# Expert stage of a mixture-of-experts trunk: blocks of 32 tokens on four 32-column tiles instead of 64 tokens on two 64-column tiles

## The chip, the cores and the metric

The kernel runs on one core of a Trainium2 chip. A core has TensorE (matmuls; its weight loads are listed as PEld), VectorE (DVE), ScalarE (ACT), GpSimd (POOL), SyncE (SP, which issues DMAs here) and 16 DMA engines. Each compute engine has a sequencer of its own that runs branches, register steps, semaphore waits and register loads and hands the other instructions on; its records carry a q (PEldq is that of TensorE). The metric is device time of one launch in microseconds.

## The reference

One layer on 1040 rows (16 meta rows and 1024 tokens) of width 1024, float32:

```
h = h + concat(conformer_conv(a), short_conv(s)) @ w_out
hn = rms_norm(h)
group = top1(softmax(hn @ w_rg)); two experts = top2 of the 8 of that group
for each expert e, on its tokens:  y = (silu(x @ w_gate[e]) * (x @ w_up[e])) @ w_down[e]
h = h + weighted sum of a token's two y;   out = rms_norm(h)[16:]
```

There are 32 experts, w_gate and w_up are 1024 x 512, w_down is 512 x 1024, so 6.3 MB for each expert. With the inputs of the reference its router gives the experts these numbers of assignments (2048 in all):

```
58 160 75 64 71 34 146 72 12 21 16 18 29 11 32 5 47 125 26 62 42 121 35 20 78 84 161 72 91 113 16 131
```

Every expert gets its count rounded up to whole blocks, at least one. In blocks of 64 these are 50, in blocks of 32 they are 79:

```
64: 1 3 2 1 2 1 3 2 1 1 1 1 1 1 1 1 1 2 1 1 1 2 1 1 2 2 3 2 2 2 1 3
32: 2 5 3 2 3 2 5 3 1 1 1 1 1 1 1 1 2 4 1 2 2 4 2 1 3 3 6 3 3 4 1 5
```

## The kernel before

Projection, convolutions, output projection and routing take the time up to about 447 us. Tables made by VectorE then say for each slot (a block) which expert it has (slot_expert), in which of two landing buffers that expert's weights lie (slot_even), and the rows to gather and scatter (gidx, sidx).

The expert stage is written by hand for each engine, with semaphores between them. SyncE loads each expert's weights in 12 chunks of 512 KB (4 gate, 4 up, 4 down) into the landing buffer raw, which holds two experts. For every slot anew, ScalarE copies the gate chunks (gate_copy) and VectorE the up and down chunks (up_copy, down_copy) from raw, at an address held in a register, to the fixed tiles cur, from which TensorE reads.

TensorE's loop runs over slots s, and each trip does, in this order: the gate and up products of the next slot (gate_up(s+1)), in their middle the transposes of hid of this slot (turn_hid), then the transposes of the gathered rows of slot s+2 (turn_x), then the down products of this slot (down(s)). A slot of 64 tokens stands on 64 columns of the array: gate goes to PSUM partitions 0 to 63, up to 64 to 127, so two matmul instructions with 512 moving columns each form a pair on two column tiles (lines 1283 and 1284; down: 1294 and 1295). A slot has eight such pairs for gate and up and four for down. One fp32 instruction appears as two passes in the records.

Between them ScalarE applies silu (silu), VectorE multiplies (hidden, writes hid), ScalarE copies the transposed tiles (xt_copy, ht_copy) and writes the scaled result y_sb (y_copy), and GpSimd gathers rows to x_g (gather) and scatters y_sb to y_rows (scatter). hid of slot s+1 is made from the one PSUM bank that the gate_up of slot s+2 writes, so gate_up waits for hid.

Of the kernel before, what the change touches and what calls it, by code (L numbers as in the profile page):

```python
# [25 lines left out]
P = 128  # L26
# [21 lines left out]
TOK = 64  # L48
# [4 lines left out]
NTHR = SEQ // TOK - 1  # L53
MAX_LAST = NE + MAXB - 2
SLOTS = MAX_LAST + 4
EPS = 1e-6
HD = D // 2
# [29 lines left out]
def trunk(nc, x, meta, w_in, chan, g_mix, w_out, g_ffn, w_rt, b_rt, w_gate, w_up, w_down, g_fin, out):  # L87
# [64 lines left out]
    thr = r("thr", [P, NTHR, NE])  # L152
# [6 lines left out]
    more = r("more", [P, NTHR, NE])  # L159
# [22 lines left out]
    count = r("count", [P, NE])  # L182
    nblk = r("nblk", [P, NE])
# [12 lines left out]
    cur = [at(f"cur{c}", [P, D], F32, R1 + NC * D * 4 + 4 * D * c if c < 4 else R2 + 4 * D * (c - 4)) for c in range(NC)]  # L196
    xt = at("xt", [P, 4, P], F32, R2 + 4 * D * (NC - 4))
    r = Bump(R4, ST)
    hid = r("hid", [P, F])
    sil = r("sil", [P, F])  # L200
    ht = r("ht", [P, KF, TOK])
    y_sb = r("y_sb", [P, HD])
    x_g = r("x_g", [P, HD])
    g_fin_b = r("g_fin_b", [P, D])

# [16 lines left out]
    upper = r("upper", [P, 1])  # L222
    gidx = r("gidx", [P, SLOTS], I32)
    sidx = r("sidx", [P, SLOTS], I32)
    wgt = r("wgt", [P, SLOTS])
    gidx_cur = r("gidx_cur", [P, 1], I32)
    sidx_cur = r("sidx_cur", [P, 1], I32)
    slot_expert = r("slot_expert", [1, SLOTS], I32)
    slot_even = r("slot_even", [1, SLOTS], I32)
    expert_last = r("expert_last", [1, NE], I32)  # L230

# [62 lines left out]
    up_in = sem("up_in")  # L294
    down_in = sem("down_in")
# [3 lines left out]
    idx_ok = sem("idx_ok")  # L299
    xg_zero = sem("xg_zero")  # L300
    gathered = sem("gathered")
# [7 lines left out]
    y_out = sem("y_out")  # L309
# [39 lines left out]
    def _(sp):  # L349
# [32 lines left out]
        def load_chunk(e, c, even):  # L382

            if c < GUC:
                src, q = (w_up if c % 2 else w_gate), c // 2
            else:
                src, q = w_down, c - GUC
            if isinstance(e, int):
                ap = src[e]
            else:  # L390
                ap = src[bass.ds(e, 1)].rearrange("a r f -> (a r) f")
            if c < GUC:
                ap = ap.rearrange("(h p k) f -> h p (k f)", h=2, k=4)[q // 2][:, (q % 2) * D:(q % 2 + 1) * D]
            else:
                ap = ap.rearrange("(p k) f -> p (k f)", k=KF)[:, q * D:(q + 1) * D]
# [30 lines left out]
        def load_gate_up(e, even):  # L426
# [5 lines left out]
        def load_down(e, even):  # L432
            slot = last_slot(e - 2)
# [4 lines left out]
        load_gate_up(2, 1)  # L438
        with sp.Fori(0, (NE - 4) // 2) as i:
            load_gate_up(2 * i + 3, 0)  # L440
            load_down(2 * i + 2, 1)
            load_gate_up(2 * i + 4, 1)
            load_down(2 * i + 3, 0)
        load_gate_up(NE - 1, 0)
        load_down(NE - 2, 1)
        load_down(NE - 1, 0)

        last = sp.value_load(expert_last[0:1, NE - 1:NE], min_val=NE - 1, max_val=MAX_LAST)
        sp.dma_start(g_fin_b[:], g_fin.partition_broadcast(P)).then_inc(g3_in, 16)
        sp.wait_ge(y_out, last * 16 + 16)  # L450
# [11 lines left out]
    def _(pool):  # L462
# [27 lines left out]
        own.step(nc.gpsimd.memset(upper[0:TOK, :], 0.0))  # L490
        own.step(nc.gpsimd.memset(upper[TOK:P, :], 1.0))
        nc.gpsimd.tensor_copy(ones_r[:], ones[:]).then_inc(rconsts, 1)
        nc.gpsimd.tensor_copy(tri_r[:], tri[:]).then_inc(rconsts, 1)
        for ap, pattern, base, cm in (
                (iota_r[:], [[0, 2], [1, TOK]], 0, 0), (iota_s[:], [[1, SLOTS]], 0, 0), (part[:], [[0, 1]], 0, 1),
                (rev[:], [[-1, NEG]], NEG, 0), (thr[:], [[TOK, NTHR], [0, NE]], TOK, 0),
# [19 lines left out]
        def gather(g, copies):  # L516

            if not isinstance(g, int) or g:
                pool.wait_ge(xt_done, g)
            nc.gpsimd.tensor_copy(gidx_cur[:], column(gidx, g)).then_inc(idx_ok, 1)  # L520
            pool.wait_ge(idx_ok, copies)
            nc.gpsimd.indirect_dma_start(  # L522
                out=x_g[:], out_offset=None, in_=hn_rows.rearrange("t (h c) -> (t h) c", h=2),
                in_offset=bass.IndirectOffsetOnAxis(ap=gidx_cur[:, 0:1].bitcast(U32), axis=0),
                bounds_check=g + 2 * SEQ - 1, oob_is_err=False).then_inc(gathered, 16)

        def scatter(g, copies):

            if not isinstance(g, int) or g:
                pool.wait_ge(y_out, g * 16)  # L530
            nc.gpsimd.tensor_copy(sidx_cur[:], column(sidx, g)).then_inc(idx_ok, 1)
            pool.wait_ge(idx_ok, copies)
            pool.wait_ge(y_ev, g + 1)
            nc.gpsimd.indirect_dma_start(  # L534
                out=y_rows.rearrange("t (h c) -> (t h) c", h=2),
                out_offset=bass.IndirectOffsetOnAxis(ap=sidx_cur[:, 0:1].bitcast(U32), axis=0),
                in_=y_sb[:], in_offset=None,
                bounds_check=g + 4 * SEQ - 1, oob_is_err=False).then_inc(y_out, 16)

        for g in range(3):
            gather(g, g + 1)
        pool.wait_ge(tables, 1)
        last = pool.value_load(expert_last[0:1, NE - 1:NE], min_val=NE - 1, max_val=MAX_LAST)
        gather(3, 4)
        scatter(0, 5)
        with pool.Fori(1, MAX_LAST + 1) as i:
            with pool.If(i < last):
                gather(i + 3, 2 * i + 4)
                scatter(i, 2 * i + 5)  # L550
            with pool.Else():
                with pool.If(i < last + 1):
                    scatter(i, 2 * i + 4)
# [3 lines left out]
    def _(act):  # L557
# [149 lines left out]
        def gate_copy(g, q, e, even):  # L707
# [4 lines left out]
            nc.scalar.copy(cur[2 * q][:], raw_chunk(even, 2 * q)).then_inc(gate_in, 1)  # L712

        def xt_copy(count):
            act.wait_ge(xt_done, count)
            nc.scalar.copy(xt[:], split8(ps[:, 4, :])).then_inc(xt_copied, 1)

        def silu(count):
            act.wait_ge(gu_used, count)
            nc.scalar.activation(sil[TOK:P, :], ps[0:TOK, 0, :], ACT.Silu).then_inc(sil_done, 1)  # L720

        def ht_copy(s):

            act.wait_ge(ht_done, s + 1)
            nc.scalar.copy(ht[:], split8(ps[:, 6, :])[:, :, TOK:P]).then_inc(ht_copied, 1)  # L725

        def y_copy(s, copies):

            act.wait_ge(down_used, s * DNC + DNC)
            act.wait_ge(idx_ok, copies)  # L730
            nc.scalar.activation(y_sb[:], ps[:, 2, :], ACT.Copy, scale=wgt[:, bass.ds(s, 1)]).then_inc(y_ev, 1)  # L731
# [3 lines left out]
        gate_copy(0, 0, 0, 1)  # L735
        gate_copy(0, 1, 0, 1)
        act.wait_ge(tables, 1)
        gate_copy(0, 2, 0, 1)
        gate_copy(0, 3, 0, 1)
# [6 lines left out]
        xt_copy(1)  # L746
        after = expert_of(1)
        for q in range(NQ):
            gate_copy(1, q, *after)
        silu(NQ)  # L750
        xt_copy(2)
        with act.Fori(0, MAX_LAST + 1) as s:
            with act.If(s < last):

                after = expert_of(s + 2)
                for q in range(NQ):
                    if q == 2:
                        ht_copy(s)
                    gate_copy(s + 2, q, *after)
                silu(s * NQ + 2 * NQ)  # L760
                xt_copy(s + 3)
                y_copy(s, 2 * s + 5)
            with act.Else():
                with act.If(s < last + 1):
                    ht_copy(s)
                    y_copy(s, 2 * s + 4)
# [11 lines left out]
    def _(dve):  # L778
# [175 lines left out]
        dve.wait_ge(rconsts, 8)  # L954
# [79 lines left out]
        step(v.tensor_scalar(expert_last[:], s_end[0:1, :], -1.0, None, ALU.add))  # L1034

# [3 lines left out]
        step(v.tensor_scalar(sidx[:], sid[:], 2.0, upper[:], ALU.mult, ALU.add))  # L1039
        v.tensor_scalar(gidx[:], gid[:], 2.0, upper[:], ALU.mult, ALU.add).then_inc(gidx_ready, 1)  # L1040
# [7 lines left out]
        def up_copy(g, q, e, even):  # L1048
# [3 lines left out]
            v.tensor_copy(cur[2 * q + 1][:], raw_chunk(even, 2 * q + 1)).then_inc(up_in, 1)  # L1052

        def down_copy(g, c, e, even):
# [3 lines left out]
            v.tensor_copy(cur[GUC + c][:], raw_chunk(even, GUC + c)).then_inc(down_in, 1)  # L1058

        def hidden(g):  # L1060
# [3 lines left out]
            else:  # L1064
                dve.wait_ge(xg_zero, 2)
            v.tensor_tensor(hid[TOK:P, :], ps[TOK:P, 0, :], sil[TOK:P, :], ALU.mult).then_inc(hid_done, 1)  # L1066

        for q in range(NQ):
# [11 lines left out]
        for q in range(NQ):  # L1080
            up_copy(1, q, *after)
        hidden(0)
        with dve.Fori(0, MAX_LAST + 1) as s:
            with dve.If(s < last):
                after = expert_of(s + 2)
                for q in range(NQ):
                    up_copy(s + 2, q, *after)
                hidden(s + 1)
                now = expert_of(s + 1)
# [257 lines left out]
```

## Time and profile before

| | |
|---|---|
| time before, median of 3 runs | 1139.78 us (1137.3 to 1140.59) |
| the profiled execution | 1140.55 us, span 1138.6 us |
| mean granted TensorE clock | 0.938 of full |
| TensorE busy | 996.3 us, 88% of the span |
| VectorE busy | 645.4 us, 57% |
| ScalarE busy | 446.4 us, 39% |
| GpSimd busy | 213.3 us, 19% |
| read from HBM | 248.30 MB |
| first and last y_sb copy | 487.8 and 1094.1 us |

The span runs from the first to the last instruction of the profiled execution. Busy time of an engine is the time in which one of its instructions ran; matmuls are pipelined and two tiles overlap, so the sum over instructions is more than the busy time. The DMA share is the mean busy share of the 16 DMA engines.

### The profile page before, as it was taken

What the parts mean: (1) busy time and instruction counts of PE and PEld (TensorE: products, weight loads), DVE (VectorE), ACT (ScalarE), POOL (GpSimd) and SP (SyncE); (2) the same over time, 40 slices, a digit from 0 to 9 for tenths busy, and PEclk for the clock granted to TensorE, in tenths of its full rate; (3) what the DMA queues carried; (4) which work ended last, traced back from release to release, by engine and by line L of the source; (5) the groups of instructions that cost most, each with busy time, mean ns of one, the idle gap of its engine ahead of it and who ended that gap; (6) DMA issues with size and microseconds to landing.
All of it is one profiled execution on the core that took longest, in us unless ns stands there. A gap on an engine that the chain in (4) does not pass through costs nothing.

```text
span 1138.6 us, 19970 instructions
## 1 busy us (share of the span) xinstructions
PE 996.3 (88%) x4951; PEld 577.7 (51%) x4951; DVE 645.4 (57%) x843; ACT 446.4 (39%) x616; POOL 213.3 (19%) x255
## 2 busy tenths in 40 slices
PE   5999999995599962799999999879989999999930
PEld 4999999992388861233333333323333333333310
DVE  6398898888732237255455454435445555545538
ACT  6412121003522220355545554344455455555533
POOL 1512222102500002022121221212122212212210
PEclk9999999997799975799999999999999999999975
DMA  7711100001522254268967999999999976688047
GB/s 254 255 56 37 55 18 0 19 1 55 188 109 74 74 174 152 108 255 341 368 265 274 402 415 415 416 417 416 417 418 419 406 296 243 253 283 321 19 160 292
DMA packets 76211, 260.12 MB, mean 228 GB/s; under 512 B 12660, under 2 KB 12788, under 8 KB 76192
## 3 DMA queue, kind: packets, MB, share of 16 engines
q1 hardware_dynamic: 68032, 243.08, 55.7%
q0 software_dynamic: 8160, 16.80, 4.0%
q8 instruction: 10, 0.16, 0.1%
q14 instruction: 9, 0.07, 0.0%
HBM read 248.30 MB, written 21.50 MB: 237 GB/s over the span
## 4 chain that ended last, share of the span: by engine, by line
PE 65%; DMA 21%; DVE 8%; issue 2%; SPq 2%; ACT 1%; DVEq 1%; ACTq 0%; POOL 0%; POOLq 0%
PE ps L1283 20%; PE ps L1294 10%; DMA raw<-in_w_gate 10%; PE ps L1117 9%; PE ps L1119 9%; PE ps L1118 9%; DMA raw<-in_w_up 5%; DMA raw<-in_w_down 4%; PE ps L1261 2%; PE ps L1267 2%; PE ps L1219 2%; DVE mix L829 1%; PE ps L1126 1%; SPq L398 1%; DMA x_g<-hn_rows,gidx_cur 1%
## 5 line engine op out<-in xcount | busy, mean ns | idle before, releaser
L1283 PE MATMUL ps<-cur,xt 128*64 128x512 f32 x800 | 372.9, 610 | 20.1 <-DVE hid L1066 19.4
L1284 PE MATMUL ps<-cur,xt 128*64 128x512 f32 x800 | 373.1, 611 | 0.0
L712 ACT COPY cur<-raw 128x1024 f32 (+1 forms) x204 | 213.4, 1047 | 243.0 <-PE ps L1284 162.7
L1052 DVE COPY cur<-raw 128x1024 f32 (+1 forms) x204 | 146.5, 725 | 222.2 <-PE ps L1284 141.8
L1283 PEld LDWEIGHTS ps<-cur,xt 128*64 128x64 f32 x800 | 107.0, 140 | 233.5 <-issue 226.4
L1294 PE MATMUL ps<-cur,ht 128*64 128x512 f32 x400 | 182.4, 599 | 3.1 <-ACT ht L725 3.1
L1295 PE MATMUL ps<-cur,ht 128*64 128x512 f32 x400 | 182.4, 599 | 0.0
L829 DVE SCALAR_TENSOR_TENSOR mix<-a_buf,chan_sb,mix 128x1024 f32 x120 | 167.9, 1399 | 16.8 <-DVE mix L827 0.2
L1058 DVE COPY cur<-raw 128x1024 f32 (+1 forms) x200 | 127.8, 690 | 72.8 <-PE ps L1295 38.6
L1117 PE MATMUL ps<-xn_hi,wi_hi 128*128 128x346 f32 (+1 forms) x480 | 155.1, 323 | 0.6 <-DVE xn_lo L799 0.6
L1119 PE MATMUL ps<-xn_hi,wi_lo 128*128 128x346 f32 (+1 forms) x480 | 154.7, 322 | 0.0
L1118 PE MATMUL ps<-xn_lo,wi_hi 128*128 128x346 f32 (+1 forms) x480 | 154.7, 322 | 0.0
L1284 PEld LDWEIGHTS ps<-cur,xt 128*64 128x64 f32 x800 | 107.3, 140 | 0.0
L1294 PEld LDWEIGHTS ps<-cur,ht 128*64 128x64 f32 x400 | 50.6, 136 | 94.9 <-issue 87.8
L1117 PEld LDWEIGHTS ps<-xn_hi,wi_hi 128*128 128x128 f32 x480 | 90.7, 189 | 0.9 <-DVE xn_lo L799 0.9
L1119 PEld LDWEIGHTS ps<-xn_hi,wi_lo 128*128 128x128 f32 x480 | 90.8, 189 | 0.0
L1118 PEld LDWEIGHTS ps<-xn_lo,wi_hi 128*128 128x128 f32 x480 | 90.7, 189 | 0.0
L534 POOL DMA_INDIRECT y_rows<-y_sb,sidx_cur x50 | 55.4, 1109 | 153.1 <-ACT y_sb L731 153.1
L473 POOL TENSOR_TENSOR wi_lo<-stage,wi_hi 128x1024 fp32r<-128x1024 f32 x20 | 52.8, 2641 | 151.0 <-ACT wi_hi L589 150.9
L731 ACT ACTIVATE y_sb<-ps,wgt 128x512 f32<-128x512 f32 x50 | 34.5, 690 | 91.9 <-PE ps L1295 91.9
L520 POOL COPY gidx_cur<-gidx 128x1 int32 (+1 forms) x52 | 10.1, 194 | 319.8 <-PE ps L1261 317.6
L522 POOL DMA_INDIRECT x_g<-hn_rows,gidx_cur x52 | 60.2, 1158 | 41.7 <-POOL gidx_cur L520 40.9
(170 smaller groups left out, 981.8 us busy)
## 6 DMA issues: line engine op xcount, KB each, us to landing
raw<-in_w_gate SPq DMA_DIRECT2D x128, 512.0 KB, 12.8
raw<-in_w_up SPq DMA_DIRECT2D x128, 512.0 KB, 14.3
raw<-in_w_down SPq DMA_DIRECT2D x128, 512.0 KB, 14.6
stage<-in_w_in SPq DMA_DIRECT2D x20, 512.0 KB, 4.3
ys<-y_rows SPq DMA_DIRECT2D x16, 512.0 KB, 9.9
x_in<-in_x SPq DMA_DIRECT2D x8, 512.0 KB, 4.6
stage<-in_w_out SPq DMA_DIRECT2D x8, 512.0 KB, 10.1
x_res<-in_x SPq DMA_DIRECT2D x8, 512.0 KB, 4.2
```

The lines of the kernel that those rows point to most:

```text
L522: nc.gpsimd.indirect_dma_start(out=x_g[:], out_offset=None, in_=hn_rows.rearrange("t (h c) -> (t h) c", h=2), in_offset=bass.IndirectOffse ...
L712: nc.scalar.copy(cur[2 * q][:], raw_chunk(even, 2 * q)).then_inc(gate_in, 1)
L829: ins = v.scalar_tensor_tensor(out=y, in0=src, scalar=const(k), in1=y, op0=ALU.mult, op1=ALU.add)
L1052: v.tensor_copy(cur[2 * q + 1][:], raw_chunk(even, 2 * q + 1)).then_inc(up_in, 1)
L1058: v.tensor_copy(cur[GUC + c][:], raw_chunk(even, GUC + c)).then_inc(down_in, 1)
L1117: mm(o, s_hi, m_hi_, start=start, stop=False)
L1118: mm(o, s_hi, m_lo_, start=False, stop=False)
L1119: return mm(o, s_lo, m_hi_, start=False, stop=stop)
L1283: mm(ps[0:TOK, 0, :], x_k, cur[2 * q][:, cols], start=start, stop=stop)
L1284: ins = mm(ps[TOK:P, 0, :], x_k, cur[2 * q + 1][:, cols], start=start, stop=stop)
L1294: mm(ps[0:TOK, 2, :], ht[:, c, :], cur[GUC + c][:, 0:HD], start=c == 0, stop=c == DNC - 1)
L1295: mm(ps[TOK:P, 2, :], ht[:, c, :], cur[GUC + c][:, HD:D], start=c == 0, stop=c == DNC - 1).then_inc(down_used, 1)
```

## The change

A slot has 32 tokens. Four matmul instructions with 256 moving columns each form a group on four 32-column tiles: the first half of the gate columns on PSUM partitions 0 to 31, the second half on 32 to 63, the two halves of up above them. The first half of gate is no longer copied: TensorE reads it from raw at a register address (gate_of), for which it loads slot_even into a register for every slot. ScalarE copies only the other half of the gate chunks and takes over the fourth up chunk from VectorE. x_g, xt, y_sb, the index tiles and the PSUM bank of gate and up are now double; the loops are unrolled by two; the transposes of hid and of x stand together in the middle of gate_up; gate chunks in raw are free when TensorE has used them (gu_used), and SyncE loads one expert after the other instead of the down chunks of one behind the gate and up chunks of the next. The count of blocks is made by an addition and a shift instead of comparisons with thr. The number of slots in the tables goes from 66 to 100.

```diff
-TOK = 64
+TOK = 32
...
-            nc.scalar.copy(cur[2 * q][:], raw_chunk(even, 2 * q)).then_inc(gate_in, 1)
+            nc.scalar.copy(gate_cur[q][:], raw_chunk(even, 2 * q).rearrange("p (j f) -> p j f", j=2)[:, :, HF:F]).then_inc(gate_in, 1)
+        def up3_copy(g, e, even):
+            if not isinstance(g, int) or g:
+                act.wait_ge(gu_used, g * NQ)
+            act.wait_ge(st_full[2 * NQ - 1], e * 16 + 16)
+            nc.scalar.copy(up_cur[NQ - 1][:], raw_chunk(even, 2 * NQ - 1)).then_inc(up3_in, 1)
...
+                    gate_copy(s + 2, 0, *after)
+                    gate_copy(s + 2, 1, *after)
+                    ht_copy(s)
+                    xt_copy(s + 2, par)
+                    gate_copy(s + 2, 2, *after)
+                    silu(s + 1, 1 - par)
+                    gate_copy(s + 2, 3, *after)
+                    up3_copy(s + 2, *after)
+                    y_copy(s, par)
...
+        def load_expert(e, even):
             slot = last_slot(e - 2)
             for c in range(GUC):
-                sp.wait_ge(up_in if c % 2 else gate_in, slot * NQ + c // 2 + 1)
+                q = c // 2
+                if c % 2 == 0:
+                    sp.wait_ge(gu_used, slot * NQ + q + 1)
+                elif q < NQ - 1:
+                    sp.wait_ge(up_in, slot * (NQ - 1) + q + 1)
+                else:
+                    sp.wait_ge(up3_in, slot + 1)
                 load_chunk(e, c, even)
...
+        def gate_of(even, q, j):
+            if isinstance(even, int):
+                return raw_chunk(even, 2 * q)[:, F * j:F * j + HF]
+            return raw[:, bass.ds(even * (ST // 4) + 2 * q * D + F * j, HF)]
...
-                    mm(ps[0:TOK, 0, :], x_k, cur[2 * q][:, cols], start=start, stop=stop)
-                    ins = mm(ps[TOK:P, 0, :], x_k, cur[2 * q + 1][:, cols], start=start, stop=stop)
+                    mm(ps[32:64, par, 0:HF], x_k, gate_cur[q][:, j, :], start=start, stop=stop)
+                    mm(ps[64:96, par, 0:HF], x_k, up_cur[q][:, F * j:F * j + HF], start=start, stop=stop)
+                    mm(ps[96:P, par, 0:HF], x_k, up_cur[q][:, F * j + HF:F * j + F], start=start, stop=stop)
+                    ins = mm(ps[0:32, par, 0:HF], x_k, gate_of(even, q, j), start=start, stop=stop)
                 ins.then_inc(gu_used, 1)
-                if q == 1 and middle is not None:
-                    turn_hid(middle)
+                if q == 1:
+                    turns()
...
+                    gate_up(s + 1, 1 - par, pe.value_load(slot_even[0:1, bass.ds(s + 1, 1)], min_val=0, max_val=1), turns)
                     down(s)
```

Before, TensorE's program at the head of the loop over slots, up to the transposes of hid, is this (MATMUL with its tiles and moving size, a branch, and register steps and waits of the sequencer as REGISTER_ALU and ISA):

```order
L1303 COMPARE_AND_BRANCH
L1272 REGISTER_ALU
L1274 REGISTER_ALU
L1276 ISA
L1283 MATMUL ps<-cur_122,xt 64x512
L1284 MATMUL ps<-cur_123,xt 64x512
L1283 MATMUL ps<-cur_122,xt 64x512
L1284 MATMUL ps<-cur_123,xt 64x512
L1276 REGISTER_ALU
```

At the same place it is now this, with the load of slot_even and a register step before each read of raw:

```order
L1336 COMPARE_AND_BRANCH
L1342 ISA
L1342 TENSOR_LOAD slot_even
L1342 ISA x2
L1301 REGISTER_ALU
L1303 REGISTER_ALU
L1305 ISA
L1311 MATMUL ps<-gate_cur_121,xt_134 32x256
L1312 MATMUL ps<-up_cur_125,xt_134 32x256
L1313 MATMUL ps<-up_cur_125,xt_134 32x256
L1314 ISA
L1314 MATMUL ps<-raw,xt_134 32x256
```

So four more sequencer steps, one of them a load, stand between the branch and the first matmul of a slot, and one more in each group. Before, the end of TensorE's trip was this:

```order
L1293 REGISTER_ALU
L1294 MATMUL ps<-cur_133,ht 64x512
L1295 MATMUL ps<-cur_133,ht 64x512
L1303 UNCONDITIONAL_BRANCH
```

and now it is this, with four shorter instructions in the place of two:

```order
L1323 REGISTER_ALU
L1325 MATMUL ps<-down_cur_132,ht 32x256 x4
L1336 UNCONDITIONAL_BRANCH
```

## Rows read from the trace of the kernel before

**Rows 1.** The page: the span, and busy time of TensorE.
```profile
span 1138.6 us, 19970 instructions
...
PE 996.3 (88%) x4951; PEld 577.7 (51%) x4951; DVE 645.4 (57%) x843; ACT 446.4 (39%) x616; POOL 213.3 (19%) x255
```

**Rows 2.** Sums by stretch: busy time of each engine, PEclk, DMA share, GB/s.
```profile
560.00:600.00 40.00, 40.00 (x190) 14.77 (x188) 21.14 (x31) 21.48 (x28) 8.40 (x13) 1.00 0.73 289
...
720.00:760.00 40.00, 34.35 (x146) 12.59 (x144) 15.97 (x23) 13.91 (x18) 7.41 (x9) 0.91 1.03 415
```

**Rows 3.** Timeline of ScalarE, one block: start, duration, engine, line, idle before.
```profile
595.46 0.69 ACT L731 ACTIVATE y_sb<-ps,wgt 128x512 f32<-128x512 f32 x1 [2.08 <-PE ps L1295]
597.49 1.05 ACT L712 COPY cur<-raw 128x1024 f32 x1 [1.33 <-PE ps L1284]
...
604.75 0.58 ACT L716 COPY xt<-ps 128x512 f32<-128x512 f32 x1
607.42 0.69 ACT L731 ACTIVATE y_sb<-ps,wgt 128x512 f32<-128x512 f32 x1 [2.09 <-PE ps L1295]
```

**Rows 4.** Timeline of TensorE around turn_x in the same block.
```profile
601.91 0.59 PE L1283 MATMUL ps<-cur,xt 128*64 128x512 f32 x1
601.92 0.59 PE L1284 MATMUL ps<-cur,xt 128*64 128x512 f32 x1
602.34 0.59 PE L1283 MATMUL ps<-cur,xt 128*64 128x512 f32 x1
...
603.55 0.64 PE L1294 MATMUL ps<-cur,ht 128*64 128x512 f32 x1
```

**Rows 5.** Timeline of ScalarE, 690 to 765 us: first gate copies of two experts.
```profile
708.82 1.04 ACT L712 COPY cur<-raw 128x1024 f32 x1 [4.79 <-DMA raw<-in_w_gate]
...
724.60 1.04 ACT L712 COPY cur<-raw 128x1024 f32 x1 [5.11 <-DMA raw<-in_w_gate]
```

**Rows 6.** Instructions that write y_sb (min/median/max ns, first and last start); TensorE's timeline at the stage's start.
```profile
L731 ACT ACTIVATE y_sb<-ps,wgt x50: 687/690/695, 487.8 to 1094.1; 128x512 f32<-128x512 f32 x50
...
460.41 1.11 PE L1283 MATMUL ps<-cur,xt 128*64 128x512 f32 x1 [0.67 <-ACT xt L716]
...
473.73 0.61 PE L1283 MATMUL ps<-cur,xt 128*64 128x512 f32 x1 [3.38 <-DVE hid L1066]
```

**Rows 7.** TensorE's first down matmul of a block; its sequencer by line, 591.5 to 594.2.
```profile
591.59 0.64 PE L1294 MATMUL ps<-cur,ht 128*64 128x512 f32 x1
...
L1303 PEldq COMPARE_BRANCH  x2: 83/126/169, 591.6 to 592.3; - x2
...
L1274 PEldq ALU_OP  x1: 32/32/32, 593.4 to 593.4; - x1
...
L1276 PEldq ALU_OP  x1: 32/32/32, 593.8 to 593.8; - x1
...
L1298 PEldq TENSOR_LOAD <-expert_last x1: 489/489/489, 447.0 to 447.0; - x1
...
L1298 PEldq SEQ_ASSERT  x1: 32/32/32, 447.7 to 447.7; - x1
```

**Rows 8.** Timeline of VectorE and of GpSimd, one block.
```profile
592.80 0.69 DVE L1066 TENSOR_TENSOR hid<-ps,sil 64x512 f32<-64x512 f32 x1 [0.97 <-ACT sil L720]
594.55 2.50 DVE L1058 COPY cur<-raw 128x1024 f32 x4 [1.05 <-PE ps L1295]
597.63 0.87 DVE L1052 COPY cur<-raw 128x1024 f32 x1 [0.58 <-issue]
...
596.97 1.03 POOL L534 DMA_INDIRECT y_rows<-y_sb,sidx_cur  x1 [2.92 <-ACT y_sb L731]
```

**Rows 9.** Timeline of GpSimd: a gather; then landing of all gathers to x_g.
```profile
592.80 1.05 POOL L522 DMA_INDIRECT x_g<-hn_rows,gidx_cur  x1 [0.80 <-POOL gidx_cur L520]
...
DMA to landing us min/median/max: 2.2/5.9/11.2
```

**Rows 10.** Timeline of VectorE while the tables are made.
```profile
438.39 0.70 DVE L1030 TENSOR_TENSOR val_s<-one_s,wk_lo 128x528 fp32r<-128x528 f32 x1
```

More of the change, by code:

```diff
@@ L221, in trunk @@
     unread = r("unread", [P, 1])
[L222 to L227, printed above, removed]
+    quarter_of = r("quarter_of", [P, 1])
+    gidx_cur = [r(f"gidx_cur{i}", [P, 1], I32) for i in range(2)]
+    sidx_cur = [r(f"sidx_cur{i}", [P, 1], I32) for i in range(2)]
     slot_expert = r("slot_expert", [1, SLOTS], I32)
@@ L436, in load_down @@
                 load_chunk(e, c, even)
[L438 to L448, printed above, removed]
+        with sp.Fori(0, (NE - 2) // 2) as i:
+            load_expert(2 * i + 2, 1)
+            load_expert(2 * i + 3, 0)
         sp.dma_start(g_fin_b[:], g_fin.partition_broadcast(P)).then_inc(g3_in, 16)
-        sp.wait_ge(y_out, last * 16 + 16)
+        rounds = [sp.value_load(ends[0:1, i:i + 1], min_val=16, max_val=16 * SLOTS) for i in range(2)]
+        for i in range(2):
+            sp.wait_ge(y_out[i], rounds[i])
         for t in range(NT):
@@ L489, in _ @@
                                          pattern=[[1, P]], channel_multiplier=-1))
-        own.step(nc.gpsimd.memset(upper[0:TOK, :], 0.0))
-        own.step(nc.gpsimd.memset(upper[TOK:P, :], 1.0))
+        for n in range(4):
+            own.step(nc.gpsimd.memset(quarter_of[n * TOK:(n + 1) * TOK, :], float(n)))
         nc.gpsimd.tensor_copy(ones_r[:], ones[:]).then_inc(rconsts, 1)
@@ L534, in scatter @@
+        def scatter(s, par, before):
+            if before is not None:
+                pool.wait_ge(y_out[par], before * 16)
+            nc.gpsimd.tensor_copy(sidx_cur[par][:], column(sidx, s)).then_inc(si_ok, 1)
+            pool.wait_ge(si_ok, s + 1)
+            pool.wait_ge(y_ev, s + 1)
             nc.gpsimd.indirect_dma_start(
-                out=y_rows.rearrange("t (h c) -> (t h) c", h=2),
-                out_offset=bass.IndirectOffsetOnAxis(ap=sidx_cur[:, 0:1].bitcast(U32), axis=0),
@@ L543, in _ @@
         pool.wait_ge(tables, 1)
         last = pool.value_load(expert_last[0:1, NE - 1:NE], min_val=NE - 1, max_val=MAX_LAST)
[L545 to L553, printed above, removed]
+        for s in range(2):
+            gather(s + 3, 1 - s)
+            scatter(s, s, None)
@@ L556, in _ @@
+        with pool.Fori(1, PAIRS) as i:
+            for par in range(2):
+                with pool.If(2 * i + par < last):
+                    gather(2 * i + par + 3, 1 - par)
+                    scatter(2 * i + par, par, i)
+                with pool.Else():
+                    with pool.If(2 * i + par < last + 1):
+                        scatter(2 * i + par, par, i)
     @block.scalar
@@ L1034, in _ @@
         step(v.tensor_scalar(expert_last[:], s_end[0:1, :], -1.0, None, ALU.add))
+        for i in range(2):
+            step(v.tensor_scalar(ends[0:1, i:i + 1], s_end[0:1, NE - 1:NE], float(1 - i), None, ALU.add))
+        step(v.tensor_scalar(ends[:], ends[:], 1, None, ALU.arith_shift_right))
+        step(v.tensor_scalar(ends[:], ends[:], 16.0, None, ALU.mult))
         dve.wait_ge(inv_out, 1)
@@ L1079, in _ @@
         after = expert_of(1)
-        for q in range(NQ):
+        for q in range(NQ - 1):
             up_copy(1, q, *after)
[L1082 to L1089, printed above, removed]
-                for c in range(DNC):
-                    down_copy(s + 1, c, *now)
+        hidden(0, 0)
+        with dve.Fori(0, PAIRS) as i:
+            for par in range(2):
+                s = 2 * i + par
+                with dve.If(s < last):
+                    after = expert_of(s + 2)
+                    for q in range(NQ - 1):
+                        up_copy(s + 2, q, *after)
+                    hidden(s + 1, 1 - par)
+                    now = expert_of(s + 1)
+                    for c in range(DNC):
+                        down_copy(s + 1, c, *now)
         def f_out(t):
```

234 lines of the change are left out of this document (120 added, 114 removed).

## The prediction

> **What bounds the kernel now.** I read the page first, then the sums by stretch, then the order of work inside one block on each engine, the sequencer's own records, and last the ends of the expert stage. The page gives TensorE 88% of the span [rows 1]; the stage of the experts is more than half of it. The sums by stretch show two regimes. From 560 to 600 us TensorE is busy 40.00 of 40 us and the DMA share is 0.73; from 720 to 760 TensorE has 34.35 us and the DMA share is 1.03 [rows 2]. So blocks are bound by TensorE, except where experts of one block follow each other and the weights (6.3 MB each) are the bound.
>
> In the TensorE regime one block takes 11.96 us, the distance of two y_sb copies, 595.46 and 607.42 [rows 3]. It is made of twelve pairs of matmul instructions (eight gate/up, four down) and two stretches of transposes. One instruction leaves two passes in the records. Passes start 0.43 us apart (601.91, 602.34), the two column tiles 0.01 us apart, and the next pair of instructions comes after 0.86 us. The four transposes and their switch take the rest of 602.34+0.43 to 603.55, about 0.8 us [rows 4]. 12 x 0.857 + 2 x 0.84 = 11.96 us. In the weight regime the first gate copy of an expert comes at 708.82 and the next expert's at 724.60: 15.8 us for an expert; I use 15.9 [rows 5]. The first y_sb copy is at 487.8, the last at 1094.1: 606.3 us, which is 48 x 11.96 + 5.2 for the last block + 27 us of waiting for weights [rows 6].
>
> **The change on TensorE.** The routing gives 50 blocks of 64 tokens (the x50 of y_sb [rows 6]) and 79 of 32. A group is now four instructions of 256 columns on four tiles. If four tiles run side by side as two do, a group takes half of 0.857 us, 0.43 us. A block has eight gate/up groups and four down groups: 5.14 us; the four transposes now stand in one stretch, 0.84 us. Sum: 5.98 us.
>
> What is added is the sequencer. How far it runs ahead can be read: the branch behind the last of the eight down instructions (L1303) is recorded at 591.6, and the first of these eight starts at 591.59 [rows 7]. So eight instructions can be queued. Before, eight were four pairs, 3.4 us of work; now they are two groups, 0.86 us. Behind the last down instruction the sequencer needs: the branches of loop and If, from 591.6 to the second one at 592.3 and a step behind it, 0.8 us, or about 0.5 between the two halves of the unrolled loop, mean 0.65; the load of slot_even, which TensorE did not have inside its loop, by its one load before the stage 0.49 us, and 447.0 to 447.7 = 0.7 us to the end of the check behind it; and the register and wait steps before the first matmuls, 0.4 us from L1274 at 593.4 to the step of L1276 behind them at 593.8 [rows 7]. Together 1.75 us, of which 0.86 lies under queued work: 0.9 us open, and 0.2 us from issue to start. Bounds: 0 if the load overlaps and the queue is deeper for short instructions, 1.6 us if the load also waits for the array to finish. I take 1.1, so **7.1 us a block on TensorE**. The eight register steps before the raw reads fall inside groups of 0.43 us and cost nothing as long as steps stay near 0.03 us [rows 7].
>
> Here a rule bears on the term. The Trainium skill, "TensorE: Matmul & The Clock Gate", gives TensorE a queue of 64 entries in the table at its head. If that meant 64 instructions the open time would be 0 and the first rival below would be the result; the branch record shows eight of these fp32 instructions.
>
> **The change on ScalarE.** From the y_sb copy to the next block's first gate copy it takes 2.03 us (595.46 to 597.49), nearly all of it branches and two loads [rows 3]; this stays. Then four half gate copies; the nearest row for 512 columns is the xt copy, 0.58 us: 2.35. One full up copy, 1.05. xt, silu and ht have half the columns or less: 0.4, 0.4 and 0.25, estimated from the same row. Sum 6.5 us, under 7.1. **On VectorE**: hid to the first down copy 1.75 us (592.80 to 594.55), four copies in 2.50, so starts 0.60 apart and 1.8 us to the last start, 1.3 us from there to the up copy at 597.63, which takes 0.87, two more at 0.62 [rows 8]. Sum 6.95 us. **On GpSimd**, counted from a block's first matmul: y_sb copy at 6.1, scatter 1.5 later (595.46 to 596.97) and 1.03 long [rows 3, 8], index copy and wait 1.0, landing 5.9 in the median [rows 9]: 15.5 us, shorter by 0.2 as the y_sb copy is. Its turn comes two blocks on, at 2 x 7.1 + 2.1 = 16.3: hidden, with 1 us to spare.
>
> **The stage.** 77 x 7.1 = 547 us, + 2.9 for the last block (down alone), + waits for weights. Experts 8 to 14 with one block each need 15.9 instead of 7.1: 7 x 8.8 = 62 us. Experts 16, 19, 20, 22 with two blocks (14.2) lack 1.7 each: 7; the ends of such runs about 3. Sum 622 us against 606.3: **+15.3 us**. That is where the gain goes: the work on TensorE falls from 598 to 472 us (79 x 5.98), but 87 us of it are given to the sequencer and 45 more to weights that cannot come faster.
>
> **Start.** First matmul 460.41, first y_sb copy 487.8: 27.4 us, in which the second gate_up waits 3.38 us for hid (one PSUM bank) and the first runs partly at half clock [rows 6]. After: gate_up at half then full clock 5.6, transposes 0.5, two quarters 1.7, the rest of the silu path (table load included) 0.6, transposes 0.84, two quarters 1.7, down 1.7, copy start 0.4: 13.1 us. **-14 us**. **Tables.** Slots go from 66 to 100; eight operations of 528 columns at 0.70 us grow to 800, +0.35 each, +2.8 [rows 10]; one comparison and one sum of 480 columns, about as long by that row, give way to two short ones, about -1; the matmuls behind them stay nearly as long: **+2 us**. **Packets.** Gathers and scatters move the same bytes in 1 KB pieces, twice as many: 0 to +10 us where weights bound, I take +1.
>
> Sum: 15.3 - 14 + 2 + 1 = +4.3 us on 1140.55 us (span 1138.6 us [rows 1] and 2 around it), that execution being 0.8 above the median of 1139.78: 1144 us.
>
> **Rivals.**
> (1) The forecast: TensorE's open time of about 1.1 us a block, 1144 us (1134 to 1156). 0.38.
> (2) The other side: the sequencer's gap is hidden. Then VectorE is the bound, 6.95 us, or 6.8 if its first up copy takes 0.69 like the others: 0.15 to 0.3 less in each of the 55 blocks not bound by weights, 8 to 17 us, 1131 us. For it speaks that the 0.49 us load is the first of its kind on TensorE and may be slower than later ones; it decides from an open time under 0.95 us. 0.22.
> (3) Four tiles run less than four abreast. At 20% over, a group takes 0.515 us, twelve groups +1.0 us, a block 7.9, with 55 to 60 blocks counting: +44 us, 1188 us. Against it: two tiles lose nothing at all [rows 4]. For it: no row shows four. 0.18. The Trainium skill ("TensorE: Matmul & The Clock Gate", Part 3) measures 2.38 times for three column tiles of 32, 0.79 of full; with that a group would take 0.54 us, a block 8.4, and the run about 1200 us.
> (4) Small packets and late gathers: landing has a maximum of 11.2 us [rows 9]; if saturated queues make it the rule, every block under load takes 8 to 9 us: +15 us, 1158 us. 0.12.
> (5) The change does not do what it says: tiles run two by two. A group takes 0.86, a block over 11 us: 1400 us. 0.03.
> (6) All waits overlap and ScalarE's 6.5 us is the bound: 1105 us. 0.07.
>
> **Chances.** From no change a measurement can tell about 0.3% (3.4 us). Faster: (2), (6) and a fifth of (1): 0.36. Same: the middle of (1): 0.14. Slower: 0.50. The range leaves out (5), half of (6) and the upper part of (3): 1110 to 1195 us; the likeliest case alone 1134 to 1156.
>
> **What the profile after would show.** Passes of four tiles starting 0.21 us apart (else (3) or (5)); TensorE idle of about 1 us before the first gate_up matmul of each block, released by nothing ("issue") or its own sequencer, and 6.9 to 7.3 us between y_sb copies where experts have several blocks; a load of slot_even on TensorE's sequencer of 0.3 to 0.5 us; 15.9 us a block for experts 8 to 14 with DMA share near 1; the first y_sb copy about 12 us earlier. The prediction is wrong if the idle time is under 0.5 or over 1.6 us, if groups take over 0.45 us, or if the clock, which is full while TensorE is always busy, is granted at half in the stretches with 1 us gaps; the first block at half clock shows what that costs, 1.11 against 0.59 us for a pass [rows 4, 6].

## The result and the profile after

The changed kernel takes 1149.06 us (median of 5 runs, 1146.86 to 1151.58), the kernel before 1138.47 us (5 runs). The ratio is 1.0095, 95% interval 1.0083 to 1.0108: about 1% slower. The profiled execution has a span of 1147.0 us against 1138.6.

The page of the changed kernel: span, and busy time of TensorE. Against [rows 1] TensorE is busy 80 us less, and the run is 8 us longer.

```profile
span 1147.0 us, 34251 instructions
...
PE 915.8 (80%) x10049; PEld 664.4 (58%) x10050; DVE 742.6 (65%) x1028; ACT 491.4 (43%) x928; POOL 338.0 (29%) x373
```

Sums by stretch of the changed kernel (columns as in [rows 2]):

```profile
560.00:600.00 40.00, 36.19 (x560) 21.76 (x556) 28.17 (x45) 25.36 (x50) 18.13 (x24) 1.00 0.81 320
720.00:760.00 40.00, 23.79 (x317) 12.68 (x306) 16.26 (x28) 15.85 (x30) 8.78 (x13) 0.83 1.03 417
```

TensorE, always busy there before, now has 3.8 us of idle time in 40. In the second stretch the weights bound both kernels (DMA share 1.03), and TensorE's work, now smaller, only leaves more idle time.

Instructions on y_sb in the changed kernel, then three of them in ScalarE's timeline:

```profile
L744 ACT ACTIVATE y_sb<-ps,wgt x79: 463/467/477, 469.3 to 1101.9; 128x256 f32<-128x256 f32 x79
```

```profile
590.49 0.47 ACT L744 ACTIVATE y_sb<-ps,wgt 128x256 f32<-128x256 f32 x1
...
597.37 0.47 ACT L744 ACTIVATE y_sb<-ps,wgt 128x256 f32<-128x256 f32 x1
...
603.75 0.47 ACT L744 ACTIVATE y_sb<-ps,wgt 128x256 f32<-128x256 f32 x1
```

The first y_sb copy comes 18.5 us earlier than in [rows 6], the expert stage (first to last copy) takes 632.6 us where it took 606.3 (+26.3), and what follows the last copy takes 45.1 for 44.5 us: -18.5 + 26.3 + 0.6 = +8.4 us, the difference of the spans. A slot takes 6.4 and 6.9 us in turn, 6.65 in the mean.

TensorE's timeline around the head of a slot in the changed kernel: passes of the four tiles, a down product (the view ends at 603 us, so 20 of its 32 passes are counted), and the next slot's first matmul.

```profile
597.47 0.38 PE L1311 MATMUL ps<-gate_cur,xt 128*32 128x256 f32 x1
...
597.59 0.38 PE L1314 MATMUL ps<-raw,xt 128*32 x1
597.68 0.38 PE L1311 MATMUL ps<-gate_cur,xt 128*32 128x256 f32 x1
...
597.90 0.38 PE L1311 MATMUL ps<-gate_cur,xt 128*32 128x256 f32 x1
```

```profile
601.62 1.26 PE L1325 MATMUL ps<-down_cur,ht 128*32 128x256 f32 x20
```

```profile
603.99 0.40 PE L1311 MATMUL ps<-gate_cur,xt 128*32 128x256 f32 x1 [0.46 <-issue]
```

The four tiles start within 0.12 us, and the next pass comes after 0.21 to 0.22 us: a group takes 0.43 us, half of the pair in [rows 4]. TensorE's sequencer between the down product at 601.62 and that matmul at 603.99:

```profile
L1336 PEldq COMPARE_BRANCH  x2: 68/118/169, 602.1 to 602.8; - x2
...
L1342 PEldq FUSED_REGOPS  x2: 46/98/151, 603.0 to 603.4; - x2
L1342 PEldq TENSOR_LOAD <-slot_even x1: 298/298/298, 603.1 to 603.1; - x1
L1342 PEldq SEQ_ASSERT  x1: 18/18/18, 603.6 to 603.6; - x1
```

From the branch behind the last down instruction (602.1) to the first matmul (603.99) it works for 1.9 us without a wait. The eight passes of the down product end at 601.62 + 8 x 0.216 = 603.35, so 0.65 us are open (0.46 in the profile's idle time, as a pass is drawn longer than the distance to the next). The other half of the unrolled loop has no branch back, and its slots are 0.45 us shorter: 0.2 us open.

Waits of TensorE from 470 to 1100 us in the changed kernel (who waited, for whom, us in total, times, longest). These rows are the key to the result:

```profile
PE ps L1325 <- ACT ht L738: 55.1, 15, 7.9
PE ps L1286 <- DMA x_g<-hn_rows,gidx_cur: 36.7, 22, 3.9
PE ps L1311 <- issue: 17.3, 35, 1.8
```

The first row is weights that come late (their copies stand ahead of ht on ScalarE). The second is new: TensorE stands 22 times, for 36.7 us, before the transposes of gathered rows. One of them, in the timelines of GpSimd and of TensorE:

```profile
498.46 1.14 POOL L539 DMA_INDIRECT y_rows<-y_sb,sidx_cur  x1 [2.52 <-ACT y_sb L744]
499.60 0.54 POOL L525 COPY gidx_cur<-gidx 128x1 int32 x1
500.93 1.46 POOL L527 DMA_INDIRECT x_g<-hn_rows,gidx_cur  x1 [0.80 <-POOL gidx_cur L525]
```

```profile
507.71 0.50 PE L1286 MATMUL ps<-ident,x_g 128*128 128x128 f32 x2 [1.48 <-DMA x_g<-hn_rows,gidx_cur]
```

The gather issued at 500.93 stands behind the scatter of 498.46, and that behind the y_sb copy of 497.1. It is used at 507.71, 6.8 us after its issue, and lands just then; 5.9 us was the median before [rows 9]. TensorE had come for it 1.48 us sooner, 5.3 us after the issue, and where nothing holds a slot up it comes after 5.2 us. The 22 late gathers are used 5.6 to 7.5 us after their issue. Most of these waits fall in slots in which gate_up goes over to a new expert, when SyncE issues the next weights.

The start of the stage, TensorE's timeline in the kernel before and in the changed one:

```profile
458.60 1.13 PE L1261 MATMUL ps<-ident,x_g 128*128 128x128 f32 x4 [13.18 <-DMA x_g<-hn_rows,gidx_cur]
```

```profile
455.06 0.70 PE L1286 MATMUL ps<-ident,x_g 128*128 128x128 f32 x2 [8.84 <-DMA x_g<-hn_rows,gidx_cur]
...
456.23 0.64 PE L1311 MATMUL ps<-gate_cur,xt 128*32 128x256 f32 x1 [0.46 <-ACT xt L729]
```

The gathered rows of the first slot, half as many bytes, are there 3.5 us earlier (that the bytes are the reason no run shows). From the first gate_up matmul to the first y_sb copy it takes 13.1 us instead of 27.4.

### The profile page after: what moved, and what is told of

Same layout as the page of the kernel before. It is cut to its first block, busy times and chain, and to the rows that moved or that the text cites. A ratio compares the mean times of both kernels' runs of the same rounds, so it can differ in the third digit from the quotient of the medians.

```text
span 1147.0 us, 34251 instructions
## 1 busy us (share of the span) xinstructions
PE 915.8 (80%) x10049; PEld 664.4 (58%) x10050; DVE 742.6 (65%) x1028; ACT 491.4 (43%) x928; POOL 338.0 (29%) x373
## 4 chain that ended last, share of the span: by engine, by line
PE 52%; DMA 27%; DVE 8%; issue 6%; ACT 3%; POOL 1%; POOLq 1%; ACTq 0%; SPq 0%; DVEq 0%
DMA raw<-in_w_up 16%; PE ps L1311 11%; DMA x_g<-hn_rows,gidx_cur 10%; PE ps L1142 9%; PE ps L1144 9%; PE ps L1143 9%; PE ps L1325 5%; PE ps L1314 2%; PE ps L1286 1%; DVE mix L848 1%; PE ps L1151 1%; PE ps L1244 1%; PE ps L1292 1%; ACT up_cur L725 1%; DVE ys L1122 1%
## 5 line engine op out<-in xcount | busy, mean ns | idle before, releaser
L1311 PE MATMUL ps<-gate_cur,xt 128*32 128x256 f32 x1264 | 312.7, 391 | 20.9 <-issue 17.7
L1313 PE MATMUL ps<-up_cur,xt 128*32 128x256 f32 x1264 | 313.2, 392 | 0.0
L1312 PE MATMUL ps<-up_cur,xt 128*32 128x256 f32 x1264 | 313.1, 392 | 0.0
L1314 PE MATMUL ps<-raw,xt 128*32 (+1 forms) x1264 | 313.1, 391 | 0.0
L719 ACT COPY gate_cur<-raw 128x512 f32 (+1 forms) x320 | 191.5, 618 | 226.4 <-PE ps L1314 128.4
L1081 DVE COPY down_cur<-raw 128x1024 f32 (+1 forms) x316 | 209.4, 726 | 90.9 <-PE ps L1325 72.5
L1075 DVE COPY up_cur<-raw 128x1024 f32 (+1 forms) x240 | 161.2, 712 | 138.7 <-DMA raw<-in_w_up 83.4
L1325 PE MATMUL ps<-down_cur,ht 128*32 128x256 f32 x2528 | 164.1, 403 | 55.2 <-ACT ht L738 55.1
L1311 PEld LDWEIGHTS ps<-gate_cur,xt 128*32 128x32 f32 x1264 | 129.3, 112 | 123.2 <-issue 60.2
L1314 PEld LDWEIGHTS ps<-raw,xt 128*32 128x32 f32 x1264 | 129.3, 112 | 13.5 <-issue 4.4
L1312 PEld LDWEIGHTS ps<-up_cur,xt 128*32 128x32 f32 x1264 | 129.4, 112 | 0.0
L1313 PEld LDWEIGHTS ps<-up_cur,xt 128*32 128x32 f32 x1264 | 129.4, 112 | 0.0
```

What stands on the lines that cost most here:

```text
L719: nc.scalar.copy(gate_cur[q][:], raw_chunk(even, 2 * q).rearrange("p (j f) -> p j f", j=2)[:, :, HF:F]).then_inc(gate_in, 1)
L1075: v.tensor_copy(up_cur[q][:], raw_chunk(even, 2 * q + 1)).then_inc(up_in, 1)
L1081: v.tensor_copy(down_cur[c][:], raw_chunk(even, GUC + c)).then_inc(down_in, 1)
L1311: mm(ps[32:64, par, 0:HF], x_k, gate_cur[q][:, j, :], start=start, stop=stop)
L1312: mm(ps[64:96, par, 0:HF], x_k, up_cur[q][:, F * j:F * j + HF], start=start, stop=stop)
L1313: mm(ps[96:P, par, 0:HF], x_k, up_cur[q][:, F * j + HF:F * j + F], start=start, stop=stop)
```

## The experiments

Two theories of where the expected gain went were set against each other first: that TensorE's wait for gathers is a matter of the order of work on GpSimd, and that it only shows waiting for weights under another name. Then, which engine sets the 6.65 us of a slot. Ratios are to the kernel before.

### The gather ahead of the scatter

```diff
-                    gather(2 * i + par + 3, 1 - par)
-                    scatter(2 * i + par, par, i)
+                    scatter_index(2 * i + par, par, i)
+                    gather(2 * i + par + 4, par)
+                    scatter(2 * i + par, par)
```

scatter_index is the part of scatter that writes sidx_cur and releases the y_sb copy; it stands first, so that this copy doesn't wait for the gather.

> The changed kernel, in which GpSimd issues a slot's gather before it waits for the y_sb of the slot four earlier, not behind that scatter; only the order on GpSimd changes. Theory A, the late gathers are a matter of GpSimd's order: a gather issued behind a scatter has 7 us to land and under weight traffic needs as much; the gather is now issued 3 us or more earlier, the waits of TensorE for x_g (36.7 us in 22 places) go to under 5 us, and the time falls by 25 to 35 us, to 1114 to 1124 us. Theory B, the weights bound the stage and the late gathers only show where TensorE waits: the waits for x_g turn into waits for weights and the time stays within 1144 to 1150 us.

1112.81 us, ratio 0.9779 (0.9760 to 0.9798): 36 us less than the changed kernel. Its waits of TensorE, 470 to 1100 us:

```profile
PE ps L1330 <- ACT ht L743: 65.3, 17, 9.0
PE ps L1316 <- issue: 15.6, 34, 0.7
```

The row of x_g is gone; that of late weights grows by 10 us. Slots still take 6.4 and 6.9 us. Theory A holds, with a gain slightly above its range. A gather is now issued a whole slot earlier, not 3 us: the one of 567.01 us is used at 578.44, 11.4 us later. Theory B is out.

### Almost no weight traffic

```diff
-            sp.dma_start(raw_chunk(even, c), ap).then_inc(st_full[c], 16)
+            if isinstance(e, int):
+                sp.dma_start(raw_chunk(even, c), ap).then_inc(st_full[c], 16)
+            else:
+                sp.dma_start(raw_chunk(even, c)[:, 0:8], ap[:, 0:8]).then_inc(st_full[c], 16)
```

> The changed kernel, in which from the third expert on each weight chunk is a transfer of 8 columns of 1024, so that almost no weight traffic is left; the output is not the reference's, the weights of the first two experts are used again. Theory A (late gathers come from weight traffic together with GpSimd's order): gathers land in 3 us, no wait for x_g is left, and every slot takes 6.4 or 6.9 us: 77 x 6.65 + 4 = 516 us from first to last y_sb copy in place of 632.6, so about 1032 us for the run. Theory C (gathers are late by their own length): waits for x_g stay near 37 us and the stage is at 550 us.

1035.22 us in one run. The waits of TensorE, 470 to 1100 us:

```profile
PE ps L1314 <- issue: 17.2, 37, 0.6
PE ps L1328 <- ACT ht L741: 5.9, 6, 1.9
...
PE ps L1289 <- DMA x_g<-hn_rows,gidx_cur: 0.2, 1, 0.2
```

Without weight traffic the gathers are in time, in their old place behind the scatter. So it takes both, a busy DMA and the late issue. The first y_sb copy is at 470.6 and the last at 990.1: the stage takes 519.5 us. Of the 113 us to the changed kernel's 632.6, 37 are late gathers; the other 76, by difference, go with the weights.

### One more load on TensorE

```diff
+                    pe.value_load(slot_even[0:1, bass.ds(s + 2, 1)], min_val=0, max_val=1)
                     gate_up(s + 1, 1 - par, pe.value_load(slot_even[0:1, bass.ds(s + 1, 1)], min_val=0, max_val=1), turns)
```

> The changed kernel with a second load of slot_even into a register of TensorE at the head of every slot, its value unused. Theory P, TensorE's sequencer sets the block: the load and its steps take 0.6 to 0.75 us more, nothing of it covered; in about 34 of the 56 slots not bound by weights it adds in full, in those that wait for a gather not: +20 to +27 us, 1170 to 1176 us, slots of 7.0 and 7.5 us. Theory V, VectorE sets the block and TensorE has room: +0 to +5 us.

1164.83 us, ratio 1.0242 (1.0222 to 1.0262): 16 us more than the changed kernel. Slots take 7.1 and 7.4 us (6.4 and 6.9 before). Waits of TensorE:

```profile
PE ps L1311 <- issue: 61.7, 66, 1.4
...
PE ps L1286 <- DMA x_g<-hn_rows,gidx_cur: 14.6, 16, 2.7
```

The load is paid in full at the head of a slot (0.6 us a slot, 44 us more of "issue"), and 22 us of it come back where TensorE had waited for a gather anyway. Theory P names the mechanism. The two rows would leave 22 us, inside its 20 to 27; 16 were measured, and where the other 6 went is not shown.

### The load of slot_even moved

```diff
-                    gate_up(s + 1, 1 - par, pe.value_load(slot_even[0:1, bass.ds(s + 1, 1)], min_val=0, max_val=1), turns)
+                    gate_up(s + 1, 1 - par, pe.snap(even_reg, min_val=0, max_val=1), turns)
+                    pe.reg_load(even_reg, slot_even[0:1, bass.ds(s + 2, 1)])
                     down(s)
```

> The changed kernel, in which TensorE loads slot_even for the next slot ahead of its down products, where its queue is full, not at the head of the slot. Theory P, TensorE's sequencer sets the block: 0.65 us of steps leave the head, of which 0.22 us was open in one half of the unrolled loop and 0.65 us in the other, so slots take 6.2 and 6.3 us: 34 slots x 0.4 = -13 us, 1136 us. Theory V, VectorE sets the block (its loop of 6.4 and 6.9 us has no wait in it): 6.4 and 6.9 us as they are, 1147 to 1150 us, though TensorE's idle time now ends with a wait.

1148.61 us, ratio 1.0092 (1.0071 to 1.0113), the time of the changed kernel. By the time alone Theory V would stand. The trace says otherwise. Two y_sb copies in ScalarE's timeline, and the waits of TensorE:

```profile
1083.04 0.47 ACT L744 ACTIVATE y_sb<-ps,wgt 128x256 f32<-128x256 f32 x1
1089.03 0.47 ACT L744 ACTIVATE y_sb<-ps,wgt 128x256 f32<-128x256 f32 x1
```

```profile
PE ps L1286 <- DMA x_g<-hn_rows,gidx_cur: 62.2, 24, 5.2
PE ps L1325 <- ACT ht L738: 54.7, 11, 7.9
PE ps L1311 <- issue: 2.1, 1, 2.1
```

Slots take 6.0 us now, TensorE's open time at the head is gone, and VectorE keeps up. But the time is given back. The wait for gathers rises from 36.7 to 62.2 us, as shorter slots leave them less time to land. And the clock is granted lower: 0.889 to 0.899 in the mean of the four runs, where the changed kernel had 0.911 to 0.919. The sums from 780 to 820 us, first in the changed kernel, then here:

```profile
780.00:820.00 40.00, 34.82 (x544) 20.43 (x540) 25.70 (x41) 23.93 (x47) 16.66 (x20) 1.00 0.89 347
```

```profile
780.00:820.00 40.00, 34.13 (x475) 18.38 (x468) 24.55 (x40) 21.60 (x44) 16.13 (x19) 0.83 0.84 325
```

TensorE is busy for as long and gets through 475 passes for 544; here it had waited 2.8 and 3.1 us for two gathers in that stretch. How much of the time each of the two takes back no run separates. So Theory P is right on the slot, and wrong on the time. VectorE's loop without visible waits at 6.4 and 6.9 us had looked like a bound; it followed TensorE. The edit does one thing more than move the load: the check of the loaded value, 0.3 us of steps behind it, is gone from the trace. Whether the load would stay hidden at its new place with the check no run shows.

### Both edits together

> The changed kernel with both edits: the gather issued ahead of the scatter, and TensorE's load of slot_even ahead of the down products. Theory P' (TensorE's sequencer sets the slot, and what the moved load gains alone is taken back by later gathers): slots of 6.0 us with no wait for x_g. Against the kernel with the gather moved, 0.65 us in some 50 slots not bound by weights is 33 us, of which weights take back about 10: 1090 us (1080 to 1100). Theory V' (the moved load is worth nothing, its equal time alone was no coincidence): 1110 to 1115 us.

1084.58 us, ratio 0.9533 (0.9508 to 0.9558). Two y_sb copies, and the waits of TensorE, 470 to 1100 us:

```profile
1021.23 0.47 ACT L749 ACTIVATE y_sb<-ps,wgt 128x256 f32<-128x256 f32 x1
1027.23 0.47 ACT L749 ACTIVATE y_sb<-ps,wgt 128x256 f32<-128x256 f32 x1
```

```profile
PE ps L1330 <- ACT ht L743: 66.0, 18, 7.6
PE ps L1316 <- ACT up_cur L730: 6.8, 7, 1.5
```

The moved load, worth nothing alone, is worth 28 us once the gathers are early; what is left to wait for is mostly weights (4.5 us of other waits stand behind these two rows). From 500 to 540 us TensorE is busy 40.00 of 40 us. This is Theory P', and the fastest form found: 54 us under the kernel before and 64 under the changed one.

### VectorE's loads taken out as well

```diff
-                    now = expert_of(s + 1)
+                    now = dve.snap(kept[0], min_val=0, max_val=NE - 1), dve.snap(kept[1], min_val=0, max_val=1)
...
+                    for reg, value in zip(kept, after):
+                        dve.reg_mov(reg, value)
```

> As the kernel with both edits, and VectorE keeps expert and buffer of the next slot in registers, so that its two loads (0.3 us each with 0.4 us of steps) ahead of the down copies are gone, 1.3 us of its sequencer a slot. If TensorE alone sets the slot at 6.0 us: no change, within 3 us of the kernel with both edits. If VectorE, with 6.0 us of copies, hid and steps, is level with it: slots of 5.9 us and 4 to 6 us less.

1084.17 us, ratio 0.9525 (0.9499 to 0.9552): no change to the kernel with both edits. VectorE isn't the bound at 6.0 us a slot.

### Both edits, almost no weight traffic

> The kernel with both edits, in which from the third expert on each weight chunk is a transfer of 8 columns; output not the reference's. What the engines alone need: slots of 6.0 us throughout, 77 x 6.0 + 4 = 466 us from first to last y_sb copy, 985 us for the run. The difference to the kernel with both edits is the price of the weights, about 105 us. If 6.0 us came only with late gathers in between (a queue of work built up while TensorE waited), it shows 6.3 us or more: 1010 us.

994.74 us in one run. The row of y_sb:

```profile
L752 ACT ACTIVATE y_sb<-ps,wgt x79: 461/467/474, 470.2 to 948.9; 128x256 f32<-128x256 f32 x79
```

The stage takes 478.7 us, with slots of 6.0 us throughout but for six around the experts of one slot each, which take 7.5 to 8.6; that is the 12 us over the expected 466, and no run tells why they do (12 small transfers for each slot are still issued there). So 6.0 us is what the engines alone need, and weights still cost the kernel with both edits 566 - 479 = 87 us.

### The raw read undone

```diff
-    gate_cur = [r(f"gate_cur{q}", [P, 2, HF]) for q in range(NQ)]
+    gate_cur = [r(f"gate_cur{q}", [P, 2, F]) for q in range(NQ)]
...
-            nc.scalar.copy(gate_cur[q][:], raw_chunk(even, 2 * q).rearrange("p (j f) -> p j f", j=2)[:, :, HF:F]).then_inc(gate_in, 1)
+            nc.scalar.copy(gate_cur[q][:], raw_chunk(even, 2 * q).rearrange("p (j f) -> p j f", j=2)).then_inc(gate_in, 1)
...
-                    ins = mm(ps[0:32, par, 0:HF], x_k, gate_of(even, q, j), start=start, stop=stop)
+                    ins = mm(ps[0:32, par, 0:HF], x_k, gate_cur[q][:, j, 0:HF], start=start, stop=stop)
...
-                    gate_up(s + 1, 1 - par, pe.value_load(slot_even[0:1, bass.ds(s + 1, 1)], min_val=0, max_val=1), turns)
+                    gate_up(s + 1, 1 - par, None, turns)
```

> The changed kernel with one part undone: ScalarE copies the gate chunks whole, 1.05 us for 0.58, and TensorE reads both gate halves from the copy at fixed addresses, with no load of slot_even. Theory S (ScalarE has 0.5 to 0.7 us of room in a slot and now needs 1.9 us more): slots of 7.7 us set by ScalarE, 1165 to 1185 us. Theory R (the raw read costs what it saves, since it brings the load to TensorE): slots of 6.4 us or less, 1149 us or less.

1173.40 us, ratio 1.0299 (1.0277 to 1.0321). The time is inside Theory S's range, and the mean slot outside the stretch bound by weights is its 7.7 us, but not because ScalarE sets it: the slots lie between 6.1 and 11.4, and the first row of TensorE's waits shows why.

```profile
PE ps L1285 <- DMA x_g<-hn_rows,gidx_cur: 70.7, 28, 6.3
```

To tell ScalarE's part from that of the gathers, the same was done to the kernel with the early gather:

> The kernel with the gather moved ahead of the scatter, and the gate chunks copied whole by ScalarE, no raw read and no load of slot_even on TensorE. The gate-copied kernel took 1173 us, but with 70.7 us of waits for x_g in place of 36.7; this run takes these waits out. Theory S (ScalarE sets the slot there): slots of 7.0 us in the mean against 6.65, so 15 to 20 us more than the 1112.8 us of the kernel with the gather moved: 1125 to 1135 us. Theory G (ScalarE is hidden and the 24 us of the gate-copied kernel were late gathers alone, set off by a later y_sb): slots of 6.3 us or less, 1100 to 1113 us.

1105.23 us, ratio 0.9700 (0.9673 to 0.9726), 8 us less than with the raw read (1112.81), with slots of 6.2 and 6.4 us. ScalarE's timeline in it:

```profile
921.40 0.47 ACT L748 ACTIVATE y_sb<-ps,wgt 128x256 f32<-128x256 f32 x1
921.84 1.99 ACT L723 COPY gate_cur<-raw 128x1024 f32 x2
...
927.54 0.47 ACT L748 ACTIVATE y_sb<-ps,wgt 128x256 f32<-128x256 f32 x1
928.27 2.00 ACT L723 COPY gate_cur<-raw 128x1024 f32 x2 [0.27 <-issue]
```

ScalarE is now busy with next to no gap. Its two loads, which left 2.03 us between y_sb and the next gate copy in [rows 3], are recorded from 920.4 to 921.5, under the up copy ahead of y_sb. The time and the slots are those of Theory G, but ScalarE isn't hidden, as that theory has it: its work of 6.15 us is the length of the shorter slots, and TensorE now waits for ht 45 times in place of 17, in every second of these slots for 0.2 us. So the raw read by itself costs more than it saves, because it brings a load to the head of TensorE's slot (6.65 against 6.28 us); with that load moved it saves 21 us (1084.58 against 1105.23), and a slot takes 6.0 us.

## Why the prediction was right and where it was wrong

The forecast was 1144 us by its likeliest case (1134 to 1156), and 1149 was measured. That the two lie so close is in good part luck: two steps missed in opposite directions, by some -30 and +37 us, and a third, the start, beside them.

**Four tiles.** A group of 0.43 us was right: passes of four tiles follow at 0.215 us, so rivals (3) and (5) are out. The page of the Trainium skill named there, "TensorE: Matmul & The Clock Gate", Part 3, gives 2.38 times for three column tiles; this trace of four tiles shows no such loss: four instructions of 256 columns take half the time of two of 512 [rows 4].

**TensorE's open time, 1.1 us a slot, was too much.** That its sequencer sets the slot was right: the load added costs in full, the load moved takes 0.65 us from a slot. The chain of 1.75 us was measured at 1.9 with the branch back, and 1.5 without it. The failed step is the cover of 0.86 us, eight queued instructions read as two groups: the branch at 602.1 stands at the start of the second of four groups, so three groups, twelve instructions and 1.25 us, were still to run. What was open is 0.65 us in one half of the loop and 0.2 in the other. By the prediction's own sign this step was wrong: it had named an idle time under 0.5 us, and the profile has 0.46 in one half and none in the other. The work of 5.98 us was right, as slots of 6.0 us show once nothing is open; in the changed kernel the transposes take up to 0.1 us more than their 0.84. A slot takes 6.65 us for 7.1, which is 77 x 0.45, 35 us less. The stage without weight traffic took 519.5 us where 550 had been worked out, 30 us less, as six slots of 7.2 to 8.5 us are in it.

**"GpSimd: hidden, with 1 us to spare" is the step that failed on the other side.** The sum was 15.5 us against a turn at 16.3, but the turn hangs on the slot: at 2 x 6.65 + 2.1 = 15.4 us there is no spare. From its issue a gather had 6.7 us by the prediction, 5.8 by this turn, and 5.2 by the trace, and under weight traffic the late ones took 5.6 to 7.5 us, not 5.9. It cost 36.7 us. Rival (4) named it, with saturated queues as its cause and 15 us as its price; the first experiment shows that order on GpSimd decides, the second that traffic is the other half. Without that traffic the small packets cost no wait. The two misses hang together: the faster TensorE is, the later its gathers, and the fourth experiment shows the exchange, 0.6 us a slot against 25 us of new waits and a lower clock. The prediction had both numbers and did not put the one into the other.

**VectorE as the bound, rival (2),** is out: with 6.0 us slots it keeps up, and its two loads are worth nothing. **ScalarE's 6.5 us, rival (6),** was too long: in the kernel with both edits its turn takes 6.0 us, with 2.0 us of loads and branches in the open and waits of at most 0.2 us. Its instructions start up to 0.1 us before the one ahead has ended, which the sum left out. So it is level with TensorE there, and in the last experiment, with four longer copies and the loads covered, its 6.15 us set the slot.

**Weights** were 72 us in the sum (62 + 7 + 3); 76 came out, by the difference 632.6 - 519.5 - 36.7. The experts with one block each took 15.3 to 15.9 us, as forecast.

**Start and tables** were -14 + 2 = -12 us; -18.5 was measured. From the first gate_up matmul to y_sb the 13.1 us came out as worked out, and the tables reach gidx 0.9 us later. What was missed is the first gather, there 4.4 us sooner after gidx, and 0.6 us less from its transposes to the first matmul.

**The sum** was +4.3 us, the spans give +8.4: the stage +26.3 in place of +15.3 (slots about -30, gathers +37, weights +4), the start -18.5 in place of -12, the end +0.6.

**The clock** stayed full from 560 to 600 us, where no gap is over 1.2 us. It is granted lower where weights bind: 0.83 from 720 to 760 us, where TensorE is idle for 40% of the time, against 0.91 before [rows 2], where it was idle for 14%; the stretch goes at the weights' pace in both kernels. It also falls behind long waits for a gather: 0.91 from 940 to 980 us in the changed kernel, at a DMA share of 0.37, where TensorE had just stood still for 3.9 us. What that costs is not in the 36.7 us, and not in the prediction.

## What to carry to other kernels

When a stage is made faster, work out every engine's turn again at the new period: a gather that nobody waited for at 12 us a block was late 22 times at 6.65, and the engine that issued it was busy for 29% of the span. An edit that shortens a slot and leaves the time as it was is not worthless; look at which wait grew, take that away, and try it again, since 0 and 36 us became 64 together. Short matmul instructions leave little cover for a sequencer, so loads and branches belong where its queue is full, not at the head of a trip.

## What the runs showed of the hardware

- Four 32-column tiles of fp32 matmuls with 256 moving columns run fully side by side: a new pass on each every 0.215 us, where two 64-column tiles with 512 columns take 0.43 us.
- A register load on TensorE's sequencer takes 0.30 us here (0.49 for the one before the stage, [rows 7]), and 0.6 us with its steps; register steps last 0.02 to 0.15 us in the records.
- The 22 late gathers of 128 rows of 1 KB landed 5.6 to 7.5 us after their issue, while the DMA engines moved 137 to 416 GB/s in the stretches of 40 us; with almost no weight traffic (35 GB/s) TensorE, coming 5.2 us after the issue, hardly waited at all (0.2 us in the whole stage).
- ScalarE's two loads, with their steps and branches, leave 2 us between y_sb and the next gate copy where its sequencer has just waited for the down product, and 0 to 0.3 us where it runs ahead under a copy of 1.04 us.
- The same busy time can hold fewer passes: 544 in 34.8 us at a granted clock of 1.00, 475 in 34.1 us at 0.83, with two waits of 2.8 and 3.1 us in that stretch.
